# Last layer: six instead of eight hidden blocks done plainly per token half, and a tenth group of pairs

### What does this kernel compute?

```python
D_MODEL = 1024; SEQ = 1024; D_FF_2 = 4 * D_MODEL
x = _ln_affine(ALPHA * x + (1 + g1) * mix, ln1_g, ln1_b)
h2 = _ln_plain(x) * (1 + sc2) + sh2
ff = jnp.square(jax.nn.relu(h2 @ w_ff1 + b_ff1)) @ w_ff2 + b_ff2
return _ln_affine(ALPHA * x + (1 + g2) * ff, ln2_g, ln2_b)
```

### Which lines change?

A constant `FIRST_KB = 6` takes the place of `DB` where it stood for the number of hidden blocks done plainly. `u0a` and `u0b` have 6 units instead of 8; `v0a` and `v0b` keep 8 units, each over 6 blocks instead of 8 (18 matmuls instead of 24), with weight loads of 768 columns. `SQUARE_GROUPS` becomes (32 - 6 - 6) / 2 = 10, so `fast2` computes thirteen pairs by seven products, ten of them with a small down product behind. The step counters run on from 6 instead of 8 when the second product begins: steps 6 and 7 of `ln1` and of the `cross` functions, and all later ones, now stand two units earlier in the order of products, beside units of `v0a` and `v0b`. Steps 14 and 15 of `ln1` on ScalarE get a loop of their own behind `v0a`. The order of GpSimd's program is unchanged.

```diff
--- before.py
+++ after.py
@@ -234,7 +234,8 @@
...
     EARLY, FAST_GROUPS, LAST_KB = 4, 6, 6
-    SQUARE_GROUPS = (FF2B - DB - LAST_KB) // 2
+    FIRST_KB = 6
+    SQUARE_GROUPS = (FF2B - FIRST_KB - LAST_KB) // 2
 
...
@@ -277,9 +278,9 @@
...
     for h in range(2):
-        plan["ff1_0" + "ab"[h]] = Product(DB, blocks(io["w_ff1"]), (h,))
-        plan["ff2_0" + "ab"[h]] = Product(DB, groups(io["w_ff2"], 0, DB), (h,))
-    plan["fast2"] = Product(4 * SQUARE_GROUPS + LAST_KB, blocks(io["w_ff1"], DB))
+        plan["ff1_0" + "ab"[h]] = Product(FIRST_KB, blocks(io["w_ff1"]), (h,))
+        plan["ff2_0" + "ab"[h]] = Product(DB, groups(io["w_ff2"], 0, FIRST_KB), (h,), FIRST_KB * P)
+    plan["fast2"] = Product(4 * SQUARE_GROUPS + LAST_KB, blocks(io["w_ff1"], FIRST_KB))
     split_product("ff2_3", DB, groups(io["w_ff2"], FF2B - LAST_KB, FF2B))
...
@@ -3669,7 +3670,7 @@
...
             t = QUARTERS[q]
-            bias = col("b_ff1", DB + 2 * p + BLOCK_OF[q])
+            bias = col("b_ff1", FIRST_KB + 2 * p + BLOCK_OF[q])
             if q < 3:
...
@@ -3725,12 +3726,12 @@
...
 
-            w = io["w_ff2"][4 * n:4 * n + 4, :, (DB + 2 * g) * P:(DB + 2 * g + 2) * P]
+            w = io["w_ff2"][4 * n:4 * n + 4, :, (FIRST_KB + 2 * g) * P:(FIRST_KB + 2 * g + 2) * P]
             return self.stage[n][:].rearrange("p (a n) -> p a n", a=4), w.rearrange("a p n -> p a n")
...
 
-            sp.dma_start(self.stage[n][:], io["w_ff1"][DB + 2 * p + n]).then_inc(self.w_landed[n], 16)
+            sp.dma_start(self.stage[n][:], io["w_ff1"][FIRST_KB + 2 * p + n]).then_inc(self.w_landed[n], 16)
 
...
@@ -3983,19 +3984,19 @@
...
         if u >= 2:
-            act.wait_ge(s_lo, DB * h + u - 1)
+            act.wait_ge(s_lo, FIRST_KB * h + u - 1)
         act.activation(half(s_t[:, u % 2, :], h), half(r_t, h), ACT.Square).then_inc(sq_ready, 1)
...
         h = g.halves[0]
-        act.wait_ge(sq_ready, DB * h + u + 1)
+        act.wait_ge(sq_ready, FIRST_KB * h + u + 1)
         act.activation(hh2[:, u, h * HALF:(h + 1) * HALF], half(s_t[:, u % 2, :], h), ACT.Copy).then_inc(s_hi, 1)
...
         h = g.halves[0]
-        dve.wait_ge(s_hi, DB * h + u + 1)
+        dve.wait_ge(s_hi, FIRST_KB * h + u + 1)
         dve.tensor_tensor(hl2[:, u, h * HALF:(h + 1) * HALF], half(s_t[:, u % 2, :], h),
...
@@ -4004,7 +4005,7 @@
...
                 pe.wait_ge(s_lo, last - 1)
-            if b == DB - 1:
+            if b == FIRST_KB - 1:
                 pe.wait_ge(s_lo, last)
...
@@ -4199,16 +4200,16 @@
...
                     a.total(pe)
-            for u in range(DB):
+            for u in range(FIRST_KB):
                 mm_unit(pe, u0a, 0, u, DB, xh, xl, arrived(pe, b) if u == 0 else None)
                 ln1.pe(pe, 1, u)
-            ready = relu_ready(pe, DB)
+            ready = relu_ready(pe, FIRST_KB)
             for u in range(DB):
-                mm_unit(pe, v0a, 0, u, DB, hh2, hl2, ready if u == 0 else None)
-                ln1.pe(pe, 1, DB + u)
-            for u in range(DB):
+                mm_unit(pe, v0a, 0, u, FIRST_KB, hh2, hl2, ready if u == 0 else None)
+                ln1.pe(pe, 1, FIRST_KB + u)
+            for u in range(FIRST_KB):
                 mm_unit(pe, u0b, 0, u, DB, xh, xl, arrived(pe, ln1.b[1]) if u == 0 else None)
-            product_pe(pe, v0b, DB, hh2, hl2, relu_ready(pe, 2 * DB))
+            product_pe(pe, v0b, FIRST_KB, hh2, hl2, relu_ready(pe, 2 * FIRST_KB))
             fast2.fast_pe(pe, ln2[0])
...
@@ -4381,24 +4382,26 @@
...
                 if u == 0:
-                    relu_half(act, u0a, DB - 1)
-                    square_half(act, u0a, DB - 1)
-                    hidden2_hi(act, u0a, DB - 1)
-                ln1.act(act, 1, DB + u)
-            for u in range(DB):
+                    relu_half(act, u0a, FIRST_KB - 1)
+                    square_half(act, u0a, FIRST_KB - 1)
+                    hidden2_hi(act, u0a, FIRST_KB - 1)
+                ln1.act(act, 1, FIRST_KB + u)
+            for u in range(FIRST_KB + DB, 2 * DB):
+                ln1.act(act, 1, u)
+            for u in range(FIRST_KB):
                 split_hi(act, u0b, 0, u + 1)
...
                 fast2.cross_act(act, u)
-            relu_half(act, u0b, DB - 1)
-            square_half(act, u0b, DB - 1)
-            hidden2_hi(act, u0b, DB - 1)
+            relu_half(act, u0b, FIRST_KB - 1)
+            square_half(act, u0b, FIRST_KB - 1)
+            hidden2_hi(act, u0b, FIRST_KB - 1)
             for u in range(DB):
...
                     split_hi(act, v0b, 0, u + 1)
-                fast2.cross_act(act, DB + u)
+                fast2.cross_act(act, FIRST_KB + u)
             fast2.fast_act(act)
...
@@ -4649,29 +4652,29 @@
...
                 ln1.a[1].add_x(dve, j)
-            for u in range(DB):
+            for u in range(FIRST_KB):
                 split_lo(dve, u0a, 0, u + 1)
...
                 ln1.dve(dve, 1, u)
-            hidden2_lo(dve, u0a, DB - 1)
+            hidden2_lo(dve, u0a, FIRST_KB - 1)
             for u in range(DB):
                 split_lo(dve, v0a, 0, u + 1)
-                ln1.dve(dve, 1, DB + u)
+                ln1.dve(dve, 1, FIRST_KB + u)
                 gated_first(dve, v0a, u)
-            for u in range(DB):
+            for u in range(FIRST_KB):
                 split_lo(dve, u0b, 0, u + 1)
...
                 fast2.cross_dve(dve, u)
-            hidden2_lo(dve, u0b, DB - 1)
+            hidden2_lo(dve, u0b, FIRST_KB - 1)
             for u in range(DB):
...
                     fast2.part_lo(dve, 0, 1)
-                fast2.cross_dve(dve, DB + u)
+                fast2.cross_dve(dve, FIRST_KB + u)
                 gated_first(dve, v0b, u)
...
```

### What did one profiled run look like?

How to read it: one execution, slowest core, us unless ns; L and a number is a source line. 1 busy time by engine, 2 the same in 40 slices (tenths; PEclk the granted TensorE clock), 3 DMA queues, 4 the chain that set the end, 5 groups by cost and what they waited for, 6 DMA issues and landing times. The chain is left out here.

```text
span 3481.3 us, 41677 instructions
## 1 busy us (share of the span) xinstructions
PE 3390.7 (97%) x15550; PEld 2731.8 (78%) x15550; DVE 2260.3 (65%) x2981; ACT 1470.3 (42%) x2352; POOL 905.6 (26%) x562
## 2 busy tenths in 40 slices
PE   9999999999999999999999999999999899999998
PEld 7767888888877777767888888878877687888886
DVE  7986566666476566667566665464567777665566
ACT  4345432333354444455432322355454454333344
POOL 0006431212261000013331120263213647111115
PEclk9999999999999999999999999999999999999999
DMA  2102222232132111112322223322231222111113
GB/s 103 43 31 79 94 77 90 79 97 73 58 100 73 31 46 44 42 55 73 106 88 90 87 82 118 97 85 91 98 97 47 82 87 89 49 49 60 50 51 107
DMA packets 96920, 260.90 MB, mean 75 GB/s; under 512 B 10480, under 2 KB 33392, under 8 KB 96752
## 3 DMA queue, kind: packets, MB, share of 16 engines
q1 hardware_dynamic: 96752, 258.64, 22.7%
HBM read 243.40 MB, written 6.82 MB: 72 GB/s over the span
## 5 line engine op out<-in xcount | busy, mean ns | idle before, releaser
L189 DVE TENSOR_TENSOR wlo<-stage,whi 128x1024 fp32r<-128x1024 f32 (+1 forms) x240 | 377.9, 1575 | 254.2 <-ACT whi L182 253.1
L206 PE MATMUL ps<-xh,whi 128*128 128x512 f32 x1368 | 524.7, 397 | 14.8 <-POOL xl L486 9.9
L206 PE MATMUL ps<-xh,wlo 128*128 128x512 f32 x1368 | 517.4, 391 | 0.0
L206 PE MATMUL ps<-xl,whi 128*128 128x512 f32 x1368 | 517.0, 391 | 0.0
L182 ACT ACTIVATE whi<-stage 128x1024 fp32r<-128x1024 f32 (+1 forms) x240 | 250.5, 1044 | 521.8 <-PE ps L206 455.1
L206 PEld LDWEIGHTS ps<-xh,whi 128*128 128x128 f32 x1368 | 258.4, 189 | 77.7 <-POOL xl L486 9.8
L206 PEld LDWEIGHTS ps<-xh,wlo 128*128 128x128 f32 x1368 | 258.3, 189 | 54.9
L206 PEld LDWEIGHTS ps<-xl,whi 128*128 128x128 f32 x1368 | 258.7, 189 | 52.8
L1725 PE MATMUL ps<-xh,whi 128*128 128x512 f32 x672 | 261.4, 389 | 0.0
L1725 PE MATMUL ps<-xl,whi 128*128 128x512 f32 x672 | 261.4, 389 | 0.0
L1725 PE MATMUL ps<-xh,wlo 128*128 128x512 f32 x672 | 261.4, 389 | 0.0
(11 more groups left out here) (593 smaller groups left out, 7767.4 us busy)
## 6 DMA issues: line engine op xcount, KB each, us to landing
stage<-in_w_ff SPq DMA_DIRECT2D x74, 512.0 KB, 3.5
stage<-in_w_gate SPq DMA_DIRECT2D x58, 512.0 KB, 3.4
stage<-in_w_up SPq DMA_DIRECT2D x58, 512.0 KB, 3.4
stage<-in_w_in SPq DMA_DIRECT2D x50, 512.0 KB, 3.4
ada<-in_w_ada SPq DMA_DIRECT2D x48, 512.0 KB, 4.3
stage<-in_w_qkv SPq DMA_DIRECT2D x43, 512.0 KB, 3.5
stage<-in_w_out SPq DMA_DIRECT2D x24, 512.0 KB, 3.4
stage<-in_w_down SPq DMA_DIRECT2D x24, 512.0 KB, 3.5
```

The lines of the kernel that those rows point to most:

```text
L189: dve.tensor_tensor(wlo[slot][:, n], stage[slot][:, n], whi[slot][:, n].bitcast(F32), ALU.subtract).then_inc(w_split, 1)
L206: done = pe.matmul(acc[:, h * HALF:(h + 1) * HALF], wt[slot][:, w], xt[:, b, h * HALF:(h + 1) * HALF], start=b == 0 and wt is whi and xt i ...
```

### How long did it take before?

| | us |
|---|---|
| median of three runs | 3485.8 |
| the profiled execution, its own time | 3483.1 |
| its span | 3481.3 |
| TensorE busy | 3390.7 |
| VectorE busy | 2260.3 |
| ScalarE busy | 1470.3 |
| GpSimd busy | 905.6 |

### What happened to the run time?

Run time went up by 0.53%.

The changed kernel takes 3503.42 us (median of 4 runs, 3501.09 to 3505.34), the kernel before 3483.68 us beside it (median of 4, 3480.39 to 3488.81): ratio 1.0053, 95% interval 1.0041 to 1.0064. It is slower by 19.7 us. 3508.0 was forecast, 4.6 us too high, with the right sign; the measured time lies inside the range of 3496 to 3520.

What follows compares the result with a forecast made beforehand. TensorE is busy 97%, but GpSimd's work was to set the fast part's start: third product -20.5 us, added group +41.2, clock +1.6, together +22.3; on the 3485.8 us median this gives 3508.1, forecast as 3508.0, range 3496 to 3520.

Steps and rivals of the forecast that it cites:

- The rival in which all stays hidden: Only the matmul count tells before the fast part: -2.3 us, or -7.0 with waits at `v0b` gone; 4%.
- The rival of cheaper additions: GpSimd's operations shrink to near 1.3 to 1.5 us, ending at +7 to +12; 9%, plus 4% for under 7 us.
- the one of dearer ones: VectorE's denser work drives more GpSimd additions to 2.15 us, or steps 7 and 9 slip: +32 to +45; 8%.
- waits at the start of `v0a`: TensorE waits 1.7 us for the last hidden block's low part, then about 0.6 us for the next weight split.
- totals of the norm start: Half b's norm totals, after the third unit of `v0a`, start at 2826.8 as before, paced by GpSimd's sums.
- `low` ends; `u0b` waits: The last low part of half b's input ends at 2858.3; TensorE, wanting it at 2854.9, waits 3.4 us.
- block 3 ends, T4 starts: In `cross_pool` on GpSimd, block 3 ends at 2914.4 and T4's first operation follows 5.3 us later, at 2919.7.
- waits in `v0b` behind steps 7 and 9: Weight splits queued behind ScalarE's steps 7 and 9, which wait for GpSimd, hold TensorE some 4 and 5 us.
- third product starts, after a wait of: The fast part's third product starts at 2945.2 instead of 2965.66, after TensorE stands nearly 7 us for weight sums.
- clock loss behind that wait: After the 7 us wait at the third product, eight matmuls run at the lower clock: +1.6 us.
- a group: Each group of seven products with its down product takes 41.2 us, waits included; one is added.
- The port rule that the prediction weighed: VectorE and GpSimd take a shared port pair for a whole instruction; all additions at 2.15 us would add some 22 us.

Runs made afterwards that it cites:

- e1: Changed kernel with the 28 additions and subtractions of low parts in `cross_pool` left out on GpSimd, 16 of 44 operations kept; 3487.87 us, ratio 1.0008.
- e4: Kernel before with twelve spare additions on GpSimd ahead of its first weight sum; 3499.95 us, ratio 1.0043.
- e8: e7 with the norm's seven plain additions of half b moved from GpSimd to VectorE; 3500.31 us, ratio 1.0050.
- e7: e5 with the splits of T2 and T3 of blocks 2 and 3 placed later and those of T1 earlier; 3508.47 us, ratio 1.0071.
- e11: Changed kernel profiled once more, nothing altered; one execution, 3502.53 us.
- e12: Kernel before profiled once more, nothing altered; one execution, 3487.09 us.
- e9: e8 with ScalarE's and VectorE's T4 halves and sixth-product split moved later in the first pair, GpSimd's fourth weight sum ahead of T4's last block; 3497.61 us.
- e5: Changed kernel with three of the first pair's four weight sums moved ahead of T4's blocks 2 and 3 on GpSimd; 3505.82 us, ratio 1.0061.
- e10: e5 with the fourth weight sum also ahead of T4's last block, and ScalarE's and VectorE's order mended as in e9; 3500.42 us, ratio 1.0046.

### Why was the prediction right, and where its terms were off?

Its mechanism is shown. GpSimd, at 26% busy the idlest engine of the page, became the bound between the norm of half b and the first weight sums; e1 takes its load away and 15.5 us go, e4 delays it in the kernel before by 17 us and that kernel is 15.2 us slower. The rival in which all stays hidden named a floor of -2.3 to -7 us; e1, with GpSimd's chain short enough, is at +3.1 (-0.7 to +6.3), and the norm's waits stay in it. The rival of cheaper additions is refuted by the 71.8 busy us (72 foreseen), and so is the one of dearer ones.

Step by step, with 4.75 us added to the times of the changed kernel so that both start `u0a` together:

| step | predicted | measured |
|---|---|---|
| waits at the start of `v0a` | 1.7 and 0.6 us | 0.65 and 1.00 |
| totals of the norm start | 2826.8, no wait named | 2826.6, after a wait of 2.20 |
| `low` ends; `u0b` waits | 2858.3; 3.4 us | 2859.4; 2.97 |
| GpSimd resumes after step 3 | 2877.6 | 2880.0 |
| block 3 ends, T4 starts | 2914.4, 2919.7 | 2915.0, 2920.3 |
| waits in `v0b` behind steps 7 and 9 | 4 and 5 us | 2.68 and 1.88 |
| T4 ends | 2940.5 | 2940.1 |
| third product starts, after a wait of | 2945.2, nearly 7 us | 2944.6, 6.30 |
| clock loss behind that wait | 1.6 us | 2.0 (12 matmuls in 4.71 us) |
| a group | 41.2 us | 41.16 (2964.96 to 3211.94, six groups) |

The stretch came out at -21.1 us for -20.5, and the whole from `u0a` on at +22.75 for +22.3. That the third product came out within 0.6 us is in part luck: `low` ended 1.1 us later than predicted and the handoff behind it took 1.3 us more, while the work from there to the end of block 3 took 1.8 us less and T4 0.9. Four sizes missed. The wait at the totals was left out: the step had three units of `v0a` end "near 2826", where its own terms (2809.8, 2.3 us of waits, three units of 4.08) give 2824.3, and they ended at 2824.4. The start of the totals was taken from GpSimd's sums and held, but the lower clock behind the wait had no term. From the start of the totals to the broadcast behind the next unit (L448) it is 7.59 us in the changed kernel, with 7 matmuls 0.43 us apart, and 6.0 by the prediction's terms (1.92 + 4.08). e8, where TensorE doesn't wait for the totals, takes 5.92 with none of these, and its third product comes 4.0 us earlier than e7's. First the changed kernel's broadcast, then e8's totals and broadcast:

```profile
2829.45 1.03 PE L448 MATMUL ps<-ident,moments 128*128 128x128 f32 x8
```

```profile
2820.13 1.84 PE L401 MATMUL ps<-share,late 128*128 128x2 f32 x16
...
2826.05 1.03 PE L448 MATMUL ps<-ident,moments 128*128 128x128 f32 x8
```

The waits behind steps 7 and 9 were called 4 and 5 us by reading ScalarE's lateness as TensorE's (e11 has one wait of 4.28 us in their place). ScalarE does stand 5.80 and 7.43 us for GpSimd at these steps,

```profile
2897.53 0.63 ACT L3594 ACTIVATE hh<-r_t 128x512 fp32r<-128x512 f32 x1 [5.80 <-POOL r_t L3576]
2910.29 0.63 ACT L3594 ACTIVATE hh<-r_t 128x512 fp32r<-128x512 f32 x1 [7.43 <-POOL r_t L3576]
```

but it works ahead of TensorE, and TensorE feels only what goes beyond that. The path from the weight sum to the third product took 1.83 us (2938.00 to 2939.83) for 1.5. And the clock loss was 2.0 for 1.6. One of the rivals was mis-sized as well: additions of 1.5 us instead of 1.64 would free 6 us and end at +16, not at +12.

None of these set the miss of the median. Of its 4.6 us, 2.1 are the base itself, 3485.8 us as the median of three runs and 3483.68 with a fourth; 2.5 are the size of the change, +22.3 for +19.7. For the second part the likely place is the profiled execution against which the sum was made: its stretch of 202.23 us had fewer matmuls at the lower clock than those of e12 and e4, and was 2.9 and 3.05 us shorter. Against e12 the change costs (3500.7 - 2760.05) - (3485.3 - 2762.76) = 18.1 us from `u0a` on, against the first profile 22.75 (2.9 of the difference lie in the stretch, the rest behind the third product), and the medians say 19.7. That this explains the whole 2.5 us isn't shown.

The Trainium skill (TensorE: Matmul & The Clock Gate, The HAM clock gate) says that at a kernel's start the number of matmuls at the lower clock varies between runs of one kernel. The 6 and 12 of the two runs above show the like behind waits in mid-kernel. The port rule that the prediction weighed (the Trainium skill, SBUF — State Buffer, Who interferes with whom) is stated there for VectorE's two-port modes and for VectorE instructions with two SBUF inputs beside a GpSimd instruction that reads SBUF. It fits what GpSimd's additions show, 1.26 to 2.36 us for one shape. But they are busy 71.8 us in sum, which is that of before within 0.4 us, so it moved nothing in GpSimd's chain.

No version tried beats the kernel before. The best of them, e9, is 3497.6 us, 5.8 less than the changed kernel, and e1, which leaves 28 of GpSimd's additions out, only comes level with the kernel before.

### What carries over to other kernels?

Before shortening a stretch, look for the least busy engine with a long run of work whose input appears inside it: count its lead over TensorE in microseconds at both ends (here about 5 of 100 us), and not its share of the span. When a first wait is removed, look at once at what the engines have queued, in program order, behind the work that came late: three versions here (e5, e7, e8) had no wait of a microsecond left at the third product and one of 5.3 to 6.4 us at the fifth. And with changes of 0.5%, read at least two profiles of the kernel before, as the stretch in question can differ by 3 us with the same waits.

### What did the runs show of the hardware?

A wait of TensorE can cost more than its length. From the third product to the mark of e9 (third snapshot of the third group) it is 88.36 us in e1 (2928.40 to 3016.76), with no wait. It is 97.21 us in e8 with one wait of 6.39, 96.98 in e7 with 6.33, 95.94 in e5 with 5.33, 91.71 in e9 with 1.82, 89.55 in e10 with 1.14, and 90.00 in the changed kernel, which has the slow start of 2.0 us and no further wait. So the wait of 1.14 us cost 1.2, and no matmul behind it was slow. The wait of 1.82 us cost 3.4, that of 5.33 cost 7.6, that of 6.39 cost 8.9: 1.5 to 2.5 us more each, with 8 to 12 matmuls at the lower level of the clock behind them. And how much more isn't fixed: 6 or 12 such matmuls behind the same waits (about 2.1 and 1.33 us) in two runs of the same kernel.
